# Up products of a feed-forward as seven block products per pair of tiles, its inner width in four parts

**Trace summary.** The page is one execution under the profiler, slowest core; times in us unless marked ns, Lnnn a source line. Parts: engine busy times, 40 slices in busy tenths (PEclk is TensorE's granted clock), DMA queues, the critical chain, the costliest instruction groups (busy, mean ns, idle before and its releaser), DMA issues.

```text
span 3145.3 us, 59692 instructions
## 1 busy us (share of the span) xinstructions
PE 2920.8 (93%) x25303; PEld 2792.1 (89%) x25303; DVE 1600.7 (51%) x2421; ACT 955.2 (30%) x1445; POOL 320.9 (10%) x362
## 2 busy tenths in 40 slices
PE   6999999989588879999999999999986689999997
PEld 3999999969577869999999999999976559999997
DVE  3665665347366545765775742443255474442442
ACT  3321223322433324221223221223243364321222
POOL 1000001000365301000001000001010001000001
PEclk9999999969799979999999999999988899999998
DMA  6443442201000013443342431221101101221221
GB/s 222 149 154 117 147 153 103 78 4 54 1 10 4 4 48 108 148 153 123 135 161 81 155 118 61 74 88 61 61 14 47 45 1 59 76 86 62 73 91 43
DMA packets 68068, 265.10 MB, mean 84 GB/s; under 512 B 7776, under 2 KB 7904, under 8 KB 67456
## 3 DMA queue, kind: packets, MB, share of 16 engines
q1 hardware_dynamic: 47808, 184.72, 17.3%
q0 software_dynamic: 20032, 76.98, 7.5%
HBM read 257.87 MB, written 3.81 MB: 83 GB/s over the span
## 4 chain that ended last, share of the span: by engine, by line
PE 87%; DVE 5%; ACT 4%; issue 2%; DMA 1%; POOL 0%; SPq 0%; ACTq 0%; DVEq 0%; POOLq 0%
PE ps L1996 37%; PE ps L1997 37%; DMA ring<-w_ada 1%; PE ps L948 1%; PE ps L1823 1%; PE ps L932 1%; ACT h_mem L1878 1%; PE ps L938 1%; PE ps L589 1%; PE ps L980 1%; PE ps L1013 1%; PE ps L1000 1%; PE ps L876 1%; PE ps L2045 1%; PE ps L1833 0%
## 5 line engine op out<-in xcount | busy, mean ns | idle before, releaser
L359 DVE TENSOR_TENSOR w_lo<-ring,w_hi 128x1024 fp32r<-128x1024 f32 (+1 forms) x307 | 401.4, 1308 | 1035.0 <-ACT w_hi L354 1034.9
L354 ACT ACTIVATE w_hi<-ring 128x1024 fp32r<-128x1024 f32 (+1 forms) x307 | 345.7, 1126 | 1026.1 <-PE ps L1997 853.0
L1996 PE MATMUL ps<-h_hi,w_hi 128*128 128x322 f32 (+1 forms) x1816 | 569.8, 314 | 18.3 <-DVE w_lo L359 10.1
L1996 PE MATMUL ps<-h_lo,w_hi 128*128 128x322 f32 (+1 forms) x1816 | 565.7, 312 | 0.0
L1997 PE MATMUL ps<-h_lo,w_hi 128*128 128x320 f32 x1816 | 565.4, 311 | 0.0
L1997 PE MATMUL ps<-h_hi,w_hi 128*128 128x320 f32 x1816 | 565.3, 311 | 0.0
L1996 PE MATMUL ps<-h_hi,w_lo 128*128 128x322 f32 (+1 forms) x1816 | 564.1, 311 | 0.0
L1997 PE MATMUL ps<-h_hi,w_lo 128*128 128x320 f32 x1816 | 563.0, 310 | 0.0
L1996 PEld LDWEIGHTS ps<-h_hi,w_hi 128*128 128x128 f32 x1816 | 344.4, 190 | 26.2 <-issue 23.5
L1997 PEld LDWEIGHTS ps<-h_hi,w_hi 128*128 128x128 f32 x1816 | 344.6, 190 | 0.4
L1996 PEld LDWEIGHTS ps<-h_lo,w_hi 128*128 128x128 f32 x1816 | 344.7, 190 | 0.0
(11 more groups left out here) (374 smaller groups left out, 4242.5 us busy)
## 6 DMA issues: line engine op xcount, KB each, us to landing
late_mem<-w_ada POOLq DMA_DIRECT2D x128, 512.0 KB, 3.9
ring<-w_up0a SPq DMA_DIRECT2D x44, 512.0 KB, 4.0
ring<-w_up0b SPq DMA_DIRECT2D x44, 512.0 KB, 3.7
ring<-w_up1a SPq DMA_DIRECT2D x44, 512.0 KB, 3.7
ring<-w_up1b SPq DMA_DIRECT2D x44, 512.0 KB, 3.7
ring<-w_down0a SPq DMA_DIRECT2D x16, 704.0 KB, 4.0
ring<-w_down0b SPq DMA_DIRECT2D x16, 704.0 KB, 4.1
ring<-w_down1a SPq DMA_DIRECT2D x16, 704.0 KB, 4.0
```

What stands on the lines that cost most here:

```text
L354: act.activation(w_hi[:, n % SPLITS, 0:cols], ring[:, r, 0:cols], ACT.Copy).then_inc(high_ready, 1)
L359: dve.tensor_tensor(w_lo[:, n % SPLITS, 0:cols], ring[:, r, 0:cols], w_hi[:, n % SPLITS, 0:cols].bitcast(F32), ALU.subtract).then_inc(spli ...
L1996: pe.matmul(left, weights, acts[:, k, at_left], start=start, stop=stop)
```

**Timings so far.**

- time, median of 3: 3147.74 us (3130.79 to 3149.84)
- profiled execution, time and span: 3146.97 us, 3145.3 us
- mean granted TensorE clock: 0.958 of full
- TensorE busy: 2920.8 us, 93%
- VectorE busy: 1600.7 us, 51%
- ScalarE busy: 955.2 us, 30%
- GpSimd busy: 320.9 us, 10%
- chain that ended last: PE 87%, DVE 5%, ACT 4%, issue 2%

**Reference program.**

```python
def modulation(cond, ada_w, ada_b):
    m = jax.nn.silu(cond) @ ada_w + ada_b
    return jnp.split(m[:, None, :], N_MOD, axis=-1)

def swiglu(h, w1, w2):
    gate, up = jnp.split(h @ w1, 2, axis=-1)
    return (jax.nn.silu(gate) * up) @ w2

def layer(x, cond, l, latent, st):
    sh1, sc1, gt1, sh2, sc2, gt2, sh3, sc3, gt3 = modulation(cond, ada_w[l], ada_b[l])
    h = rms_norm(x, norm_g[l, 0]) * (1 + sc1) + sh1
    x = x + 0.5 * gt1 * swiglu(h, ffn_w1[l, 0], ffn_w2[l, 0])
    h = rms_norm(x, norm_g[l, 1]) * (1 + sc2) + sh2
    ...
    x = x + gt2 * mix
    h = rms_norm(x, norm_g[l, 2]) * (1 + sc3) + sh3
    x = x + 0.5 * gt3 * swiglu(h, ffn_w1[l, 1], ffn_w2[l, 1])
    return x, new
```

**Modification.** The up product of a pair of tiles (gate and up of the same columns) is a product of 2x2 blocks: two tiles of weights by two halves of the inner index (4 blocks of 128 each), and these by two halves of the tokens. It is formed with seven block products in place of eight (Strassen's scheme in Winograd's order). GpSimd forms four sums of half weight tiles per pair; ScalarE and VectorE split the seven weight blocks, in four groups, into high and low parts; TensorE makes seven products of 4 x 3 matmuls, each in a bank of its own; VectorE joins them with seven additions out of PSUM, and GpSimd and VectorE apply rs. The sums of the activations are formed once per feed-forward, by GpSimd and VectorE, while its first four up tiles run in the old way. The right half of the first four blocks of h is overwritten with one of these sums. The inner width goes in four parts of 6, 5, 6 and 5 blocks (12, 10, 12 and 10 up tiles, each followed by 8 down tiles of as many blocks) in place of two of 11. The modulation weights are issued by SyncE's queue among the weight tiles, in another distribution over the tiles. Semaphores of the mixers are shared under new names.

```diff
+PARTS = "abcd"
+PART = (6, 5, 6, 5)
+MOST_F = max(PART)
+ALONE = 4
+KEYS = DB // 2
+HN = NT // 2
...
+def parts_of_layer(layer):
+
+    out = []
+    for name, blocks, k in stages_of_layer(layer):
+        if name[:2] == "up":
+            first = 2 * "ab".index(name[3])
+            for part, f in zip(PARTS[first:first + 2], PART[first:first + 2]):
+                out += [(name[:3] + part, 2 * f, DB), ("down" + name[2] + part, DB, f)]
+        elif name[:4] != "down":
+            out.append((name, blocks, k))
+    return out
+
+
...
+        def operands(n, g):
+
+            half = KEYS * P
+            if g == 0:
+                return ring[:, n % RING, :], ops[:, 2 * (n % 2), :], ops[:, 2 * (n % 2) + 1, :]
+            if g == 1:
+                return w_sum, ops[:, 4, :], ops[:, 5, :]
+            if g == 2:
+                m = n + 1
+                return ring[:, m % RING, :], ops[:, 2 * (m % 2), :], ops[:, 2 * (m % 2) + 1, :]
+            return ring[:, n % RING, half:2 * half], ops[:, 6, 0:half], ops[:, 6, half:2 * half]
+
+        def high_group(act, n, g):
+
+            q = pair_first[n]
+            if g == 0:
+                act.wait_ge(land[n % RING], 16 * (n // RING + 1))
+                if q in first_of_run:
+                    act.wait_ge(tiles_done, n + 1)
+                else:
+                    act.wait_ge(product, 6 * q - 4)
+            elif g == 1:
+                act.wait_ge(w_summed, 3 * q + 1)
+            elif g == 2:
+                act.wait_ge(w_summed, 3 * q + 3)
+                if q in first_of_run:
+                    act.wait_ge(tiles_done, n + SPLITS)
+                else:
+                    act.wait_ge(product, 6 * q)
+            else:
+                act.wait_ge(w_summed, 3 * q + 2)
+                act.wait_ge(tiles_done, n + SPLITS)
+            src, hi, _ = operands(n, g)
+            act.activation(hi, src, ACT.Copy).then_inc(op_high, 1)
+            if g == 3:
+                act.sem_inc(high_ready, 2)
+
+        def low_group(dve, n, g):
+
+            q = pair_first[n]
+            dve.wait_ge(op_high, 4 * q + g + 1)
+            if g == 1:
+                dve.wait_ge(w_summed, 3 * q + 2)
+            src, hi, lo = operands(n, g)
+            ins = dve.tensor_tensor(lo, src, hi.bitcast(F32), ALU.subtract)
+            if g < 3:
+                ins.then_inc(op_split, 1)
+            else:
+                ins.then_inc(split_ready, 2)
+
...
+        def md_issue(a):
+
+            if a in (0, 1, MD_LATE, MD_LATE + 1):
+                return tile0[0, "up0a" if a < 2 else "up1a"] + 3
+            layer, name, t = md_step[a - 2]
+            n = tile0[layer, name] + t
+            return n + 5 if n in pair_first else n + 6
+
...
+                for t in range(n):
+                    sp.wait_ge(split_ready, n0 + t + 1)
+                    r = (n0 + t) % RING
+                    sp.dma_start(ring[:, r, 0:cols], src[t]).then_inc(land[r], 16)
+                    for a in md_after.get(n0 + t, ()):
+                        sp.wait_ge(md_used, a + 1)
+                        at = w[0]["ada"][EARLY * DB + a] if a < MD_LATE else w[1]["ada"][a - MD_LATE]
+                        sp.dma_start(md_w[:, a % 2, :], at).then_inc(md_land[a % 2], 16)
+
...
+                    if behind is not None and (i, u) == (0, 1):
+                        pe.wait_ge(joined, 7 * behind + 7)
...
+            def seven(layer, name, run):
+
+                late = after_norm(layer, name)
+                left = H_WIDE if late else H_LEFT
+                e = 0 if late else EDGE
+                b0, f0, half = blk0[layer, name], free0[layer, name], KEYS * P
+
+                for at, (q, n, u) in enumerate(runs[layer, name]):
+                    b = 2 * ((b0 + runs[layer, name][0][2]) % SETS) + 7 * at
+
+                    def times(p, width, g, second, acts, k0, cols):
+
+                        _, hi, lo = operands(n, g)
+                        to = bank((b + p) % 8, width, EDGE + HN)
+                        for k in range(KEYS):
+                            at = slice(second * half + k * P, second * half + (k + 1) * P)
+                            for weights, part in ((hi, 0), (hi, 1), (lo, 0)):
+                                mm = pe.matmul(to, weights[:, at], acts[part][:, k0 + k, cols],
+                                               start=k == 0 and weights is hi and part == 0,
+                                               stop=k == KEYS - 1 and weights is lo)
+                        return mm
+
+                    h, t = (h_hi, h_lo), (t_hi, t_lo)
+                    fresh = not at and name[3] == "a"
+                    pe.wait_ge(op_split, 3 * q + 1)
+                    if at:
+                        pe.wait_ge(joined, 7 * q - 7)
+                    else:
+                        pe.wait_ge(free_dve, f0 + u - 2)
+                    times(0, e, 0, 0, h, 0, left).then_inc(product, 1)
+                    if at:
+                        pe.wait_ge(kept, q)
+                    times(1, e, 0, 1, h, KEYS, left).then_inc(product, 1)
+                    pe.wait_ge(op_split, 3 * q + 2)
+                    if at:
+                        pe.wait_ge(joined, 7 * q - 6)
+                    if fresh:
+                        pe.wait_ge(t_ready, 5 * run + 4)
+                    times(2, e, 1, 0, t, 0, slice(T2 + e, T2 + EDGE + HN)).then_inc(product, 1)
+                    if at:
+                        pe.wait_ge(joined, 7 * q)
+                    if fresh:
+                        pe.wait_ge(t_ready, 5 * run + 5)
+                    times(3, EDGE, 1, 1, h, 0, H_RIGHT).then_inc(product, 1)
+                    pe.wait_ge(op_split, 3 * q + 3)
+                    if not at:
+                        pe.wait_ge(free_dve, f0 + u)
+                    times(4, EDGE, 2, 0, t, 0, slice(T3, T3 + HN)).then_inc(product, 1)
+                    times(5, e, 2, 1, t, 0, slice(T4 + e, T4 + EDGE + HN)).then_inc(product, 1)
+                    pe.wait_ge(split_ready, RING + n + 2)
+                    times(6, EDGE, 3, 0, h, KEYS, H_RIGHT).then_inc(tiles_done, 2)
+                return q
 
...
-                        for half in "ab":
-                            linear(layer, f"up{j // 2}{half}", 2 * HALF_F, DB, h_hi, h_lo,
-                                   ready=ready if half == "a" else None, root=root if half == "a" else None)
-                            halves += 1
-                            pe.wait_ge(gated_ready, HALF_F * halves + 1)
-                            linear(layer, f"down{j // 2}{half}", DB, HALF_F, g_hi, g_lo, HALF_F * halves + 2)
+                        for part, f in zip(PARTS, PART):
+                            if part == "a":
+                                linear(layer, f"up{j // 2}a", ALONE, DB, h_hi, h_lo, ready=ready, root=root)
+                            q = seven(layer, f"up{j // 2}{part}", run)
+                            pe.wait_ge(joined, 7 * q + 1)
+                            gated += f
+                            pe.wait_ge(gated_ready, gated + 1)
+                            linear(layer, f"down{j // 2}{part}", DB, f, g_hi, g_lo, gated + 2, behind=q)
+                        run += 1
...
+                pairs = runs[layer, name]
+                for at, (q, n, u) in enumerate(pairs):
+                    last = at == len(pairs) - 1
+                    if at:
+                        high_group(act, n, 2)
+                    one = (2 * ((b0 + pairs[0][2]) % SETS) + 7 * at) % 8
+                    act.wait_ge(product, 6 * q + 1)
+                    if q:
+                        act.wait_ge(joined, 7 * q - 5)
+                    act.activation(kept1[:, e:], bank(one, e, EDGE + HN), ACT.Copy).then_inc(kept, 1)
+                    if at:
+                        silu_of(late, n - 2, u - 2, g0 + u // 2 - 1, l0)
+                        high_group(act, n, 3)
+                    else:
+                        high_group(act, n, 2)
+                        high_group(act, n, 3)
+                    if last:
+                        high_part(act, n + 2, free=6 * q + 2)
+                    else:
+                        high_group(act, n + 2, 0)
+                    if at:
+                        gated_high(g0, u // 2 - 1)
+                    if last:
+                        high_part(act, n + 3, free=6 * q + 6)
+                        silu_of(late, n, u, g0 + u // 2, l0)
+                        gated_high(g0, u // 2)
+                    else:
+                        high_group(act, n + 2, 1)
+                fblocks[0] += len(pairs) + (ALONE // 2 if name[3] == "a" else 0)
 
...
+            def form_turns(run, layer, j, k):
+
+                if k == 0:
+                    m = mod[layer][:, 3 * j * DB:(3 * j + 1) * DB, :]
+                    dve.tensor_copy(t_sum[:, :, T2:T2 + EDGE], m[:, 0:KEYS, :])
+                    dve.tensor_tensor(t_sum[:, :, T4:T4 + EDGE], m[:, KEYS:2 * KEYS, :], m[:, 0:KEYS, :],
```

(192 more changed lines are left out.)

439 lines of the change are left out of this document (261 added, 178 removed).

**Estimate beforehand.** TensorE was taken to bound the feed-forward. 142 us saved less 94 taken back at part ends, down tiles, modulation pairs and starts leaves about 50 us: 3098 us predicted, range 3035 to 3155.

**Effect.** Change in run time: +3.2%.

The changed kernel took 3245.75 us (median of 4 runs, 3241.71 to 3249.68) against 3148.79 us before (median of 4): ratio 1.032, 95% interval 1.028 to 1.036. It is slower by 97 us, where 50 us less was forecast. The profiled execution took 3241.71 us, with a span of 3239.9 us.

A forecast was written before the change was run, and what follows sets the result against it.

The forecast's parts named there:

- The saving, 142 us: Feed-forwards on TensorE: a pair of up tiles costs 12.4 us in place of 14.2; 80 pairs lose 960 matmuls, 142 us.
- VectorE's price of a pair: VectorE in each pair: some 9.5 us, 10 with the late norm's factor, 12 to 12.6 with a modulation tile.
- GpSimd below 9: GpSimd in each pair: four sums of 1.27 us and two scalings, together below 9 us.
- 25 us for the starts of parts and runs: Starts of parts and runs, where the sums of the activations must be formed: 25 us taken back from the saving.
- 17 us for the pairs beside modulation: Pairs beside modulation tiles, where the order within VectorE adds waits: 17 us taken back.
- 52 us for the ends of the parts and the shorter down tiles: About 17 us at 16 ends of up parts, 35 us in down tiles of 30 matmuls, taken back.
- 94 were forecast: Feed-forwards: total taken back from the 142 us saved, for part ends, down tiles, modulation pairs and starts.
- The way to slower that was named: Chain of GpSimd sum, ScalarE high part, VectorE low part and joins: 15 us a pair, about 3290 us; slower 0.15.

**Why the prediction was wrong.**

**Main cause.** The change turned feed-forwards that TensorE filled into ones in which it waits for VectorE and GpSimd. The seven products save what they should: in a kernel with GpSimd's sums cut to a few columns and the modulation products on VectorE cut to eight columns ("without both loads" below), six pairs take 74.3 to 74.7 us, the forecast 12.4 each. But splitting seven operands, joining seven products and the modulation fill VectorE, and GpSimd, which now sums weights in the same memory, lengthens VectorE's instructions on top of that. Taking GpSimd's part away gave back 120 of 3246 us, cutting the modulation products 111, both together 176. Within the feed-forwards alone the sum closes: 1903.3 us before, less 142 (960 matmuls of 147.7 ns), plus 48 (what four parts in place of two cost there in a kernel with eight products) is 1809 us, and without both loads they took 1815. The changed kernel's took 2007: VectorE and GpSimd cost 192 us there, more than the seven products save. The loads of the modulation weights, which the change moved to SyncE's queue, stayed in the kernel without both loads, so they are not this cost.

**The saving, 142 us: right.** 960 matmuls are gone, and the pairs run at the forecast pace where nothing holds them.

**The step that failed: VectorE's price of a pair.** The forecast put VectorE at 10 us per pair, 12 to 12.6 with a modulation tile, hence at or under TensorE's 12.4, and GpSimd below 9. These durations came from a kernel in which GpSimd worked only 11 to 44 us of each feed-forward, and no term stood for what the two do to each other. Beside GpSimd's sums a low part took 2.22 us where it takes 1.21 alone, two modulation products 4.43 us (2.48 alone). This is the timeline of VectorE over one pair with a modulation tile in the second feed-forward:

```profile
1420.48 0.49 DVE L2804 TENSOR_TENSOR sv<-ps,rest 128x322 f32<-128x322 f32 x1
...
1422.42 0.97 DVE L2747 TENSOR_TENSOR g_lo<-pv,g_hi 128x640 fp32r<-128x640 f32 x1
1423.42 4.43 DVE L2631 SCALAR_TENSOR_TENSOR late_mem<-late_mem,scond 128x1024 f32<-128x1024 f32 x2
...
1429.49 1.82 DVE L466 TENSOR_TENSOR ops<-w_mem,ops 128x1024 fp32r<-128x1024 f32 x1
...
1431.86 0.97 DVE L2834 TENSOR_TENSOR sv<-sv,rs 128x320 f32<-128x320 f32 x1 [0.15 <-DVE sv L2830]
...
1435.58 0.48 DVE L2804 TENSOR_TENSOR sv<-ps,rest 128x322 f32<-128x322 f32 x1
```

From one first join (L2804) to the next it is 15.10 us, with no idle time of VectorE but 0.15 us; 3.2 us of it are stretch (the four lines with a length of 0.97, 4.43, 1.82 and 0.97, which take 0.82, 2.48, 1.21 and 0.49 alone). Without the stretch and the modulation's 2.48 us, 9.3 us are left: the forecast 10 us were right for VectorE alone. GpSimd's work for a pair took 10.0 us (sums 6.3, scalings 3.7); at the length of its shortest instructions it would be about 7.7, so its "below 9" also held only alone. Over the four feed-forwards VectorE's stretch is 223 us. When GpSimd was kept as long busy with instructions of four columns, VectorE's durations went back and the kernel took 3172 us: 74 us are the price of the stretch itself. With GpSimd's part nearly away it took 3125: 46 more are the length of GpSimd's work in the chain of sums, splits and joins.

The Trainium skill says in its page "SBUF — State Buffer", section "SBUF: two separate sides", that GpSimd and a VectorE instruction with two SBUF inputs take turns at a shared pair of ports, each for its whole instruction. This trace agrees: behind a GpSimd sum a low part (two SBUF inputs) took 2.22 us, and the joins with one input from PSUM kept 0.49 us.

**25 us for the starts of parts and runs: the term furthest off.** Over their matmuls at 147.7 ns, the first parts (four tiles in the old way, four pairs) took 103 us more, where the first halves of the kernel before took 19 more. There VectorE forms and splits the sums of the activations between GpSimd's sums and the ordinary tiles, and these are stretched too: in the second feed-forward one such sum took 0.49 us and the next, as GpSimd began on its own, 1.87.

```profile
1283.58 0.49 DVE L2719 TENSOR_TENSOR rest<-rest 128x320 f32<-128x320 f32 x1
1283.98 1.87 DVE L2720 TENSOR_TENSOR rest<-rest 128x320 f32<-128x320 f32 x1
```

The later parts took 107 us over their matmuls, and 57 of these stand in nine pairs, the first of each later part in the first three feed-forwards: 17.0 to 21.0 us each. VectorE's order shows why: behind the last down tiles come their residual and modulation products, and only then the first join of that pair, its last two low parts and one of the next pair. In the third feed-forward (L2886 is the residual):

```profile
1926.38 2.48 DVE L2631 SCALAR_TENSOR_TENSOR late_mem<-late_mem,scond 128x1024 f32<-128x1024 f32 x2 [0.23 <-DVE x L2886]
1928.77 1.00 DVE L2886 SCALAR_TENSOR_TENSOR x<-ps,mod,x 128x128 f32<-128x128 f32 x2
1930.01 2.48 DVE L2631 SCALAR_TENSOR_TENSOR late_mem<-late_mem,scond 128x1024 f32<-128x1024 f32 x2 [0.23 <-DVE x L2886]
1932.40 0.49 DVE L2804 TENSOR_TENSOR sv<-ps,rest 128x322 f32<-128x322 f32 x1
1932.81 4.60 DVE L466 TENSOR_TENSOR ops<-ring,ops 128x1024 fp32r<-128x1024 f32 x3
```

TensorE waited 3.4 us for the first of these low parts. With the modulation products cut, these nine pairs took 12.4 to 12.8 us; with GpSimd's part nearly away, 13.6 to 16.8. Without both loads, 43 us remained in the first parts and 2 in the later ones.

**17 us for the pairs beside modulation: too small.** The other pairs of the later parts took the remaining 50 us over their matmuls.

**52 us for the ends of the parts and the shorter down tiles: about right.** Four parts alone, with eight products, cost 48 us within the feed-forwards; in the changed kernel the down tiles took 67 us over their matmuls. In all the feed-forwards took 277 us over their matmuls in place of 31 before: 246 lost where 94 were forecast. Without both loads 54 were lost.

**Not in the sum at all: the clock.** In the feed-forwards before, TensorE's pauses added up to 5 us, and it had the full clock of 2.4 GHz throughout. Afterwards 27 stretches, 140 us in all, were at half clock, 1.2 GHz, each behind a pause of TensorE of 2 us or more. Two windows of the second feed-forward (behind the length, PE's busy time; the granted clock is the third figure from the right, and the 0.96 comes from the end of an earlier such stretch), then TensorE's timeline between them:

```profile
1282.00:1287.00 5.00, 5.00 (x34) 5.00 (x33) 4.96 (x7) 1.01 (x1) 3.26 (x2) 0.96 0.00 0
```

```profile
1289.30:1299.50 10.20, 6.00 (x22) 6.00 (x23) 9.09 (x10) 4.63 (x6) 3.67 (x3) 0.50 0.00 0
```

```profile
1287.06 0.31 PE L2175 MATMUL ps<-h_hi,ops 128*128 128x320 f32 x1
1293.50 0.64 PE L2232 MATMUL ps<-h_hi,ops 128*128 128x322 f32 x1 [6.13 <-DVE ops L466]
1293.93 0.47 PE L2232 MATMUL ps<-h_lo,ops 128*128 128x322 f32 x1
```

TensorE stands for 6.4 us, waiting for VectorE's low part, and the matmuls behind it come every 0.27 us or more in place of 0.15. Over the four feed-forwards this costs about 50 us, a fifth of what was lost, so a wait of TensorE is dearer than its length. Without both loads 7 us of it were left.

**The way to slower that was named, a chain of GpSimd's sum, the splits and the joins at 15 us a pair: right in part.** In the parts behind the first, a pair took 15.2, 14.7, 13.7 and 12.7 us on average in the four feed-forwards, so 15 us was reached beside modulation only, and much of it in the first pair of a part. The length of GpSimd's work is in it (46 us); the stretch (74 us), the modulation and the clock were not in that chain.

**What stays open.** The runs do not say how much of the cost of the four parts would be there without modulation (the fourth feed-forward, which has none, paid 11 of 48 us). They do not split the 43 us that remain at the starts. That GpSimd's length costs 46 us rests on replacement instructions that kept its total, not each step; by the feed-forwards alone it is 64 us, and the stretch 72. Part of that length is itself GpSimd waiting beside VectorE (10.0 us a pair for 7.7), which no run took away by itself. The kernels with GpSimd's part away and without both loads ran once each; the kernel before ran from 3128 to 3155 us, and the code outside the feed-forwards took 1233 us in the profile of the changed kernel and 1253 in that without both loads, which is why the sums over the feed-forwards stand beside the times.

**What to carry to other kernels.**

Fewer matmuls help only as long as the engines that prepare and join their operands stay under the new, shorter time per tile; here the slack was 2.4 us of 12.4 per pair on paper, and the modulation, already there, took it. When work goes to GpSimd beside a busy VectorE, cost the VectorE instructions with two SBUF inputs anew, since each could take longer here by about one GpSimd instruction (1.21 us became 2.22, and 0.49 became 1.87), and GpSimd's own sums as well. Cutting a product into more parts shortens the tiles that cover the chain at the end of a part: count that chain (join, silu, product, two splits) against the first tile behind it, and count what VectorE still owes the tiles before, in its program's order, at the start of the next part.

**What was not expected of the hardware.**

GpSimd's instructions on four columns were far from free: 0.23 to 0.25 us of its time each in trains of nine and seven, and two of them behind a wait took 1.3 us in the scaling of 320 columns, nearly as long as the whole 320 columns in the changed kernel (1.4 to 1.7 us). And the half clock came after pauses as short as about 2 us: 10 us of stretches in the second feed-forward of the kernel with four parts alone, behind its longest pauses, of 2.3 to 2.4 us.
